# Attention heads of all token blocks as one stream, scores two heads ahead, in a hybrid encoder layer

## The diff under test

The three engines' loops over heads run past the end of a block. TensorE goes through one list of all 128 heads, with scores two ahead of the transposes, whatever block they are in. `scores_of_keys` of the next block follows the update of the old one. ScalarE copies head 7 and takes the squares of a block within heads 0 and 1 of the next. VectorE does the state, the division of the sums and the scaling within heads 1 and 2 of the next block, the backward division after head 3 in place of 4, and finishes the chunk after head 4 in place of 2. In SyncE's loop the scaled heads of block n-2, in place of n-1, are stored after the loads of block n.

```diff
--- before.py
+++ after.py
@@ -837,16 +837,14 @@
             for n, c in order1[DEEP:]:
                 load_state(n, c)
             p.load_early(sp, early)
-            for n in range(1, TILES + 2):
-                if 2 <= n < TILES:
+            for n in range(2, TILES + 2):
+                if n < TILES:
                     load_ml(n)
                     load_att(n)
-                if n <= TILES:
-                    sp.wait_ge(scaled, 1 + n)
-                    sp.dma_start(s["mix"][n, :, 0:ATT_W], ob[(n - 1) % 2][:]).then_inc(out_sent[(n - 1) % 2], 16)
-                if n >= 2:
-                    sp.wait_ge(final_ready, n - 1)
-                    sp.dma_start(s["mix"][n - 1, :, ATT_W:], ho[n % 2][:]).then_inc(ho_sent[n % 2], 16)
+                sp.wait_ge(scaled, n)
+                sp.dma_start(s["mix"][n - 1, :, 0:ATT_W], ob[n % 2][:]).then_inc(out_sent[n % 2], 16)
+                sp.wait_ge(final_ready, n - 1)
+                sp.dma_start(s["mix"][n - 1, :, ATT_W:], ho[n % 2][:]).then_inc(ho_sent[n % 2], 16)
             p.end_early(sp)
             for b in range(2):
                 sp.wait_ge(out_sent[b], 16 + 16 * TILES // 2)
@@ -971,50 +969,53 @@
                     mm = pe.matmul(pX[:, h, 0:HD], kw[n % 2][:, h, :], va[n % 2][:, h, :], start=True, stop=True)
                 mm.then_inc(upd_done, 1)
 
-            for n in range(TILES):
-                b = n % 2
+            def score(n, h):
+                b, (lo, hi) = n % 2, edges(n)
+                if h == 0:
+                    pe.wait_ge(q_in[b], 64 * (n // 2) + 64)
+                pe.wait_ge(maxed, AH * n + h + 1)
+                pe.matmul(psc[h % 2][:, lo * P:hi * P], q[b][:, h // 2, :],
+                          kk[b][:, h % 2, h // (AH // ATT_KV), lo * P:hi * P], start=True, stop=True).then_inc(scored, 1)
+
+            def turn(n, h):
                 lo, hi = edges(n)
-
-                def score(h):
-                    pe.wait_ge(maxed, AH * n + h + 1)
-                    pe.matmul(psc[h % 2][:, lo * P:hi * P], q[b][:, h // 2, :],
-                              kk[b][:, h % 2, h // (AH // ATT_KV), lo * P:hi * P], start=True, stop=True).then_inc(scored, 1)
-
-                def turn(h):
-                    pe.wait_ge(exped, 2 + AH * n + h + 1)
-                    pe.wait_ge(even_copied if h % 2 == 0 else odd_copied, AH // 2 * n + h // 2 + 1)
-                    for c in range(lo, hi):
-                        mm = pe.transpose(pT[h % 2][:, c * P:(c + 1) * P], pr[h % 2][:, c * P:(c + 1) * P], k["ident"][:])
-                    mm.then_inc(turned, 1)
-
-                def head(h):
-                    g = h // (AH // ATT_KV)
-                    pe.wait_ge(even_copied if h % 2 == 0 else odd_copied, AH // 2 * n + h // 2 + 2)
-                    for c in range(lo, hi):
-                        mm = pe.matmul(po[:, h * ATT_DIM:(h + 1) * ATT_DIM], prT[h % 2][:, c * P:(c + 1) * P],
-                                       v[b][:, c, g * ATT_DIM:(g + 1) * ATT_DIM], start=(c == lo), stop=(c == hi - 1))
-                    mm.then_inc(headed, 1)
-
-                pe.wait_ge(q_in[b], 64 * (n // 2) + 64)
-                for h in range(AH + 2):
-                    if h < AH:
-                        score(h)
-                    if h == 0:
-                        scores_of_keys(n)
-                    if 1 <= h <= AH:
-                        turn(h - 1)
-                    if h == 2:
-                        pe.wait_ge(scaled, n + 1)
-                    if h >= 2:
-                        head(h - 2)
-                    if h == 2:
-                        both(n, BWD)
-                    if h == 3:
-                        turn_keys(n)
-                    if h == 5:
-                        both(n, FWD)
-                    if h == 7 and n < LAST:
-                        update(n)
+                pe.wait_ge(exped, 2 + AH * n + h + 1)
+                pe.wait_ge(even_copied if h % 2 == 0 else odd_copied, AH // 2 * n + h // 2 + 1)
+                for c in range(lo, hi):
+                    mm = pe.transpose(pT[h % 2][:, c * P:(c + 1) * P], pr[h % 2][:, c * P:(c + 1) * P], k["ident"][:])
+                mm.then_inc(turned, 1)
+
+            def head(n, h):
+                b, (lo, hi) = n % 2, edges(n)
+                g = h // (AH // ATT_KV)
+                if h == 0:
+                    pe.wait_ge(scaled, n + 1)
+                pe.wait_ge(even_copied if h % 2 == 0 else odd_copied, AH // 2 * n + h // 2 + 2)
+                for c in range(lo, hi):
+                    mm = pe.matmul(po[:, h * ATT_DIM:(h + 1) * ATT_DIM], prT[h % 2][:, c * P:(c + 1) * P],
+                                   v[b][:, c, g * ATT_DIM:(g + 1) * ATT_DIM], start=(c == lo), stop=(c == hi - 1))
+                mm.then_inc(headed, 1)
+
+            heads = [(n, h) for n in range(TILES) for h in range(AH)]
+            score(*heads[0])
+            score(*heads[1])
+            scores_of_keys(0)
+            for at, (n, h) in enumerate(heads):
+                if at + 2 < len(heads):
+                    score(*heads[at + 2])
+                turn(n, h)
+                if h == 1:
+                    both(n, BWD)
+                if at >= 1:
+                    head(*heads[at - 1])
+                if h == 2:
+                    turn_keys(n)
+                if h == 4:
+                    both(n, FWD)
+                if h == 7 and n < LAST:
+                    update(n)
+                    scores_of_keys(n + 1)
+            head(*heads[-1])
 
         @block.scalar
         def _(act):
@@ -1058,22 +1059,29 @@
                     last = act.activation(junk[:, h * P:(h + 1) * P], hs[:, h * P:(h + 1) * P], ACT.Square, accum_out=ssq[:, h:h + 1])
                 last.then_inc(squared, 1)
 
+            def copy_odd(n, h):
+                lo, hi = edges(n)
+                act.wait_ge(turned, 2 + AH * n + h + 1)
+                act.wait_ge(headed, 2 * AH - 1 + AH * n + h)
+                act.activation(prT[1][:, lo * P:hi * P], pT[1][:, lo * P:hi * P], ACT.Copy).then_inc(odd_copied, 1)
+
             for d in (BWD, FWD):
                 decay(0, d)
             for n in range(TILES):
                 b = n % 2
                 lo, hi = edges(n)
                 act.wait_ge(den_ready, n + 1)
-                for h in range(AH + 1):
-                    if h < AH:
-                        act.wait_ge(maxed, 2 + AH * n + h + 1)
-                        act.wait_ge(turned, AH * n + h + 1)
-                        act.activation(pr[h % 2][:, lo * P:hi * P], sc[h % 2][:, lo * P:hi * P], ACT.Exp, scale=-1.0,
-                                       bias=nmax[:, b, h:h + 1], accum_out=total[:, b, h:h + 1]).then_inc(exped, 1)
-                    if h >= 1 and (h - 1) % 2 == 1:
-                        act.wait_ge(turned, 2 + AH * n + h)
-                        act.wait_ge(headed, 2 * AH - 2 + AH * n + h)
-                        act.activation(prT[1][:, lo * P:hi * P], pT[1][:, lo * P:hi * P], ACT.Copy).then_inc(odd_copied, 1)
+                for h in range(AH):
+                    act.wait_ge(maxed, 2 + AH * n + h + 1)
+                    act.wait_ge(turned, AH * n + h + 1)
+                    act.activation(pr[h % 2][:, lo * P:hi * P], sc[h % 2][:, lo * P:hi * P], ACT.Exp, scale=-1.0,
+                                   bias=nmax[:, b, h:h + 1], accum_out=total[:, b, h:h + 1]).then_inc(exped, 1)
+                    if h == 0 and n >= 1:
+                        copy_odd(n - 1, AH - 1)
+                    if h == 1 and n >= 1:
+                        squares(n - 1)
+                    if h % 2 == 0 and h >= 2:
+                        copy_odd(n, h - 1)
                     if h == 3:
                         gate(n)
                     if h == 4:
@@ -1082,10 +1090,10 @@
                         decay(n + 1, BWD)
                     if h == 6 and n < LAST:
                         decay(n + 1, FWD)
-                    if h == 8:
-                        squares(n)
                 act.wait_ge(sink_arg_ready, n + 1)
                 act.activation(sinkexp[:], sinkarg[:], ACT.Exp).then_inc(sink_exped, 1)
+            copy_odd(LAST, AH - 1)
+            squares(LAST)
 
         @block.vector
         def _(dve):
@@ -1165,46 +1173,57 @@
                                                     in1=gg[:, h * P:(h + 1) * P], op0=ALU.mult, op1=ALU.mult)
                 last.then_inc(final_ready, 1)
 
-            for n in range(TILES):
+            def divide_sums(n):
                 b = n % 2
-                lo, hi = edges(n)
-                for h in range(AH + 1):
-                    if h < AH:
-                        dve.wait_ge(scored, AH * n + h + 1)
-                        dve.wait_ge(exped, AH * n + h + 1)
-                        dve.tensor_tensor_reduce(sc[h % 2][:, lo * P:hi * P], psc[h % 2][:, lo * P:hi * P],
-                                                 bias[:, h, lo * P:hi * P], -scale, nsink[:, h:h + 1],
```

(58 more changed lines are left out.)

## The program it belongs to

```python
# group A: 8 heads of 64, 2 key/value heads, window of 128 to both sides, blocks of 128 tokens
scores = einsum('bnqkgd,bnskd->bnkgqs', qb, kb) * (Dh ** -0.5)      # 128 queries x 384 keys per block and head
scores = where(valid, scores + bias, -inf)
m = maximum(max(scores), sink)
p = exp(scores - m)
denom = sum(p) + exp(sink - m)
out = einsum('bnkgqs,bnskd->bnqkgd', p / denom, vb)
...
# group B: 4 heads of 128, mLSTM in chunks of 128 tokens, forward and backward
def step(carry, inp):                      # C: 128 x 128 state per head, n: its normaliser
    ...
    new = (a * C + b * Cl, a * n + b * nl, m_new)
s_qk = (qc @ kc.T) * exp(logD - m_t)
num = e_inter * (qc @ C0) + s_qk @ vc
den = e_inter * (qc @ n0) + sum(s_qk)
h = num / maximum(abs(den), exp(-m_t))
...
ml = rmsnorm(h_fwd + h_bwd, out_g)
ml_out = sigmoid(mo) * ml
return concatenate([att_out, ml_out]) @ w_out
```

## Baseline

| what | value |
| --- | --- |
| median of three runs | 2891.2 us |
| the profiled execution's own time | 2884.76 us |
| its span in the trace | 2883.1 us |
| TensorE busy, matmuls / weight loads | 2610.6 us (91%) / 2317.2 us (80%) |
| VectorE, ScalarE, GpSimd busy | 1432.8 us (50%), 1097.9 us (38%), 338.5 us (12%) |
| loop over the 16 blocks, 669 to 1012 us: TensorE matmuls busy | 312.88 of 343.00 us |
| same stretch: VectorE, ScalarE, GpSimd busy | 216.10, 192.03, 123.35 us |
| same stretch: granted clock, mean share of the DMA engines | 0.99, 0.61 |

### One profiled run, no edit

The page is one execution under the profiler, slowest core; times in us unless marked ns, Lnnn a source line. Parts: engine busy times, 40 slices in busy tenths (PEclk is TensorE's granted clock), DMA queues, the critical chain, the costliest instruction groups (busy, mean ns, idle before and its releaser), DMA issues. The chain is left out here.

```text
span 2883.1 us, 46365 instructions
## 1 busy us (share of the span) xinstructions
PE 2610.6 (91%) x17205; PEld 2317.2 (80%) x17205; DVE 1432.8 (50%) x2635; ACT 1097.9 (38%) x2050; POOL 338.5 (12%) x414
## 2 busy tenths in 40 slices
PE   7999999928899959989799919999999999999997
PEld 6887799927777738877588819999999999999997
DVE  6536600036666632225555476555555555555553
ACT  6533211115555531123333304444444444444442
POOL 2000000013333300010022120100000101000100
PEclk9999999959999979999899959999999999999999
DMA  5212111157666523210012235666666666666662
GB/s 168 84 63 71 59 53 61 45 144 202 163 146 166 130 99 117 87 59 1 9 66 83 85 102 192 210 209 209 209 209 208 209 208 207 207 207 207 207 205 73
DMA packets 295172, 392.11 MB, mean 136 GB/s; under 512 B 24144, under 2 KB 236112, under 8 KB 294992
## 3 DMA queue, kind: packets, MB, share of 16 engines
q1 hardware_dynamic: 285776, 355.96, 39.1%
q0 software_dynamic: 9216, 33.56, 4.6%
HBM read 324.19 MB, written 65.27 MB: 135 GB/s over the span
## 5 line engine op out<-in xcount | busy, mean ns | idle before, releaser
L2219 PE MATMUL moe_pg<-moe_xh,moe_guh 128*128 128x256 f32 x2048 | 581.8, 284 | 7.0 <-DVE moe_xl L2307 7.0
L2219 PE MATMUL moe_pg<-moe_xh,moe_gul 128*128 128x256 f32 x2048 | 579.5, 283 | 0.0
L2219 PE MATMUL moe_pg<-moe_xl,moe_guh 128*128 128x256 f32 x2048 | 579.4, 283 | 0.0
L2219 PEld LDWEIGHTS moe_pg<-moe_xh,moe_guh 128*128 128x128 f32 x2048 | 392.5, 192 | 16.7 <-issue 12.3
L2219 PEld LDWEIGHTS moe_pg<-moe_xl,moe_guh 128*128 128x128 f32 x2048 | 392.7, 192 | 3.2
L2219 PEld LDWEIGHTS moe_pg<-moe_xh,moe_gul 128*128 128x128 f32 x2048 | 392.6, 192 | 0.0
L2296 DVE TENSOR_TENSOR moe_gul<-lists_gu,moe_guh 128x2048 fp32r<-128x2048 f32 x128 | 293.5, 2293 | 178.2 <-ACT moe_guh L2244 178.2
L2244 ACT ACTIVATE moe_guh<-lists_gu 128x2048 fp32r<-128x2048 f32 x128 | 243.1, 1899 | 57.6 <-PEq L2177 57.6
L2266 ACT ACTIVATE moe_gs<-moe_pg 128x256 f32<-128x256 f32 x128 | 49.1, 384 | 465.5 <-PE moe_pg L2219 465.4
L2206 PE MATMUL moe_py<-moe_wdh,moe_hh 128*128 128x512 f32 x512 | 205.1, 401 | 0.0
L2206 PE MATMUL moe_py<-moe_wdl,moe_hh 128*128 128x512 f32 x512 | 200.4, 391 | 0.0
(11 more groups left out here) (391 smaller groups left out, 5376.3 us busy)
## 6 DMA issues: line engine op xcount, KB each, us to landing
lists_gu<-in_w_exp_gate SPq DMA_DIRECT2D x64, 1024.0 KB, 5.2
lists_gu<-in_w_exp_up SPq DMA_DIRECT2D x64, 1024.0 KB, 7.7
lists_wd<-in_w_exp_down SPq DMA_DIRECT2D x64, 1024.0 KB, 4.8
proj_w<-in_w_in SPq DMA_DIRECT2D x11, 1024.0 KB, 6.2
scratch_wide<-proj_wide SPq DMA_DIRECT2D x64, 128.0 KB, 1.7
mix_qk<-scratch_qkT SPq DMA_DIRECT2D x16, 512.0 KB, 4.2
mix_nm<-scratch_negM SPq DMA_DIRECT2D x32, 256.0 KB, 6.3
mix_ei<-scratch_eiT SPq DMA_DIRECT2D x32, 256.0 KB, 6.9
```

Of the source, the lines that this page charges most:

```text
L2219: mm = pe.matmul(pg[f % 2][:, q, :], w[f % RING][:, q, c, :], x[b][:, c, :], start=(c == 0 and n == 0), stop=(c == KD - 1 and n == 2))
```

## Timing with the edit

New time over old: 0.9912, so faster.

The changed kernel takes 2869.3 us (median of six runs, 2865.9 to 2873.1) where the kernel before took 2894.5 us beside it (2887.6 to 2902.8): a ratio of 0.9912, interval 0.9892 to 0.9931, about 25 us less. The two profiled executions are closer, 2884.8 and 2870.7 us, because the profiled one of before was faster than every timed one. Between these two traces the next phase's first matmul moves from 1022.3 to 1004.5 us, 17.8 us earlier, and the last gate matmul of the experts from 2859.6 to 2845.0. The gain is made inside the mixer's loop.

A forecast was written before the change was run, and what follows sets the result against it. The prediction took TensorE's matmuls to bound the mixer's loop: 1.84 us of waits and some 0.3 us of gaps go, about 0.4 us returns, so about 1.7 us per block over 15 seams is 25 us: 2866 us, range 2853 to 2881.

The forecast's parts named there:

- TensorE sets the pace at 21.35 us per block: In the mixer's loop over 16 token blocks, TensorE's matmuls, issued one after the other, fill nearly all of a 21.35 us block.
- waiting for the exponential, 1.84 us in two places: TensorE's transposes wait for ScalarE's exponential at the seam between blocks and in head 6, together 1.84 us per block.
- The loads start about 4 us earlier: Input loads wait only for the old block's state update, not its scaling, so start about 4 us before 821.37.
- ScalarE's wait before the decay: In head 6 ScalarE waits 2.33 us for the next block's inputs; the earlier loads should cover it.
- the seam's wait: At a block's start the first transpose comes 3.03 us after the first score, behind the old block's divisions; claimed to go.
- 0.4 us per block comes back: In head 1 the longer VectorE sequence (state, copy, division, decay) holds up the backward product, costing about 0.4 us per block.
- TensorE's second wait: TensorE's wait for the exponential in head 6, where ScalarE waits for the next block's inputs; part of 1.84 us per block.
- the 19.6 forecast: The pace claimed for the changed mixer loop: some 19.6 us per block.
- If q and k come late: Way to slower: first scores need inputs two heads before the seam; stalls over 2 us per block, about 2900 us; slower 0.05.
- Both waits together are worth 25 us: Mixer loop total: removing the seam and head 6 waits nets about 1.7 us per block, 25 us over 15 seams.

## Review

### Why the prediction came right in its time and wrong in its account

The main cause of the measured gain is the order of two things in SyncE's queue: the loads of the next block no longer stand behind the store of the old block's scaled heads. With that alone, and the heads' order of the kernel before, the kernel took 2869.7 us (ratio 0.9904), the same as the whole change with 2869.3 us (ratio 0.9912). The stream of heads with scores two ahead, which is the larger part of the diff, brought nothing on top: in the traces its loop, from the first score to the next phase's first matmul, is even 3.5 us longer than with the loads moved alone (335.7 and 332.2 us, where before it was 352.8).

- *TensorE sets the pace at 21.35 us per block, and its idle time is waiting for the exponential, 1.84 us in two places: the waits are right, the pace only in part.* 25.8 us of these waits in 14 blocks fell to none in the changed kernel. But the pace before was also that of the loads: the loads that began at 821.37 let ScalarE's decay go at 834.18, and the next ones began at 842.94, behind the store of that block's scaled heads. With 512 KB less to load per block and nothing else changed, the kernel before took 2867.1 us (ratio 0.9913) and 20.38 us per block. And 21.35 us was an undisturbed block; the mean was 21.89.
- *The loads start about 4 us earlier and cover ScalarE's wait before the decay: right, and undervalued.* With the loads moved alone, the time from the state update to the first load fell from 5.5 us in most blocks to 1.14, ScalarE's wait of 37.1 us for the inputs disappeared, and with it TensorE's second wait. The block went from 21.41 to 20.38 us (medians). The mean fell more, from 21.89 to 20.42, since the kernel before has two blocks of over 24 us in its trace, with a TensorE wait of 2.47 and 2.63 us and the clock low behind it, and none is left. By the two traces that is 18.5 us up to the next phase's first matmul, of which the phases behind it gave back 4.8: the profiled executions took 2884.8 and 2871.0 us. The timed gain of 26 us is larger because the profiled execution of before was 11 us faster than the median beside it (2895.9). Where those 11 us lie no trace shows.
- *The stream removes the seam's wait as well, and only 0.4 us per block comes back, at VectorE: this step failed.* The seam's wait went, and VectorE's hold-up was small (2.1 us in 13 blocks, on weight loads). The missing term is a new wait for DMA, 14.7 us in 14 blocks, 1.05 us per block. The first score is asked two heads earlier, while its q, k and v are the last to land, 15.1 to 17.8 us after the loads start, and the loads start only 4.48 us after the previous block's first score: 19.6 us at best. Three of the stalls (1.62, 1.76 and 2.85 us) were each followed by a stretch with a low clock (0.83 over ten microseconds); there the state update, and with it the next loads, came 5.00 us after the first score in place of 3.34. The mean block is 20.76 us in place of the 19.6 forecast. With 512 KB per block fewer to load, and the queries scaled by stale values, the same stream took 19.18 us per block and 2850.7 us in all, so the engines' side of the forecast's sum was if anything too careful. No run loaded q, k and v ahead of the other inputs, which would be the next thing to try.
- *If q and k come late, the time ends on the other side: the mechanism was named right and thought unlikely, and it acts in every block.* It acts by 1.05 us, not over 2. With the loads put back behind the store and the stream kept, it was about 7 us per block, the block took 28.4 us and the kernel 2982.1 us. The two parts of the change are thus not of one kind: the loads can go alone, the stream cannot.
- *Both waits together are worth 25 us: the total came out in part by luck.* The two traces differ by only 17.8 us up to the next phase and 14.1 us in all. The wait for inputs, 14.7 us, was missing from the sum. What made up for it was missing too: the two blocks of over 24 us, and a median of before (2894.5 us) that lay 10 us above the profiled execution from which the sum was drawn.

What the stream is worth shows only where inputs land in time. Without those 512 KB the kernel with the old order of heads and early loads took 2867.3 us (ratio 0.9916) and the stream 2850.7 us (ratio 0.9845), 0.7% less. They were measured on two chips, each beside the kernel before. From the first score to the next phase the traces have 332.1 and 313.2 us.

The second head of lead matters too. With one head of lead the changed kernel took 2883.2 us and 21.21 us per block. There the score of head 1 stands behind the state update in TensorE's queue, VectorE begins its work of head 1 that much later (it waited 100.8 us for scores in 14 blocks, against 4.0), and the backward product waited 1.13 us per block for it. That is the hold-up that the forecast counted at 0.4 us.

### What to carry to other kernels

When work is pulled ahead of a seam, follow its inputs as well as its engine: close the ring from the instruction that frees the buffers, over the load, to the first reader, and add it up before and after (here 4.48 + 15.15 us). If that sum is above the engine's own work (here 19.18 us), a longer lead may only change the name of the wait, as here from the exponential to the inputs. Where a diff bundles a reordered queue of loads with a reordered engine, run each alone; here one line's place in SyncE's queue was worth the whole of it.

### What the runs showed of the hardware

- Short waits can cost more than their length. In the changed kernel TensorE stood idle 1.62 us, and the same value product of six matmuls then took 1.38 us, and 0.78 us at the next head:

```profile
825.56 1.38 PE L977 MATMUL mix_psc<-mix_k,mix_q 128*128 128x384 f32 x2 [1.62 <-DMA mix_v<-scratch_wide]
...
827.38 1.38 PE L995 MATMUL mix_po<-mix_v,mix_prT 128*128 128x64 f32 x6
...
829.95 0.78 PE L995 MATMUL mix_po<-mix_v,mix_prT 128*128 128x64 f32 x6
```

  The window 820 to 830 has a granted clock of 0.83, a mix of the two levels, 2.4 and 1.2 GHz. From the first score to the state update 5.00 us passed (825.56 to 830.56), where behind a stall of 0.24 us it was 3.34 (804.54 to 807.88): 1.66 us on top of the stall. A stall of 1.52 us at 848.15 was followed by no such stretch. The Trainium skill, "TensorE: Matmul & The Clock Gate", section "HAM oscillation — how this bites in real kernels", tells of a kernel whose waits for DMA let the clock fall at each tile; this trace agrees that such waits can do it, with three such falls at 14 waits, the shortest of them behind 1.62 us. In the kernel with late loads ten waits of about 7 us bring the clock to 0.85 over the stretch.
- A loop without such stalls is very even: with the loads moved alone, twelve of fourteen blocks lie between 20.38 and 20.39 us.
